# Bias copies and gate loads behind the value slots' loads, the linear-attention gate in fp32r, and the first attention block in another order

## The chip, the core and the metric

The kernel runs on one core of one Trainium2 chip. The metric is the device time of one execution in microseconds, the median of three runs. The engines are TensorE (PE; its weight loads are listed as PEld), VectorE (DVE), ScalarE (ACT), GpSimd (POOL) and SyncE (SP). SP and POOL issue the transfers here, each through a DMA queue of its own.

## The reference

One decoder layer over 1024 tokens of width 1024, in float32. What matters here:

```python
ada = silu(c) @ w_ada + b_ada            # shift1, scale1, gate1, shift2, scale2, gate2
h = rms_norm(x) * (1 + scale1) + shift1
q_a, k_a, v_a, q_g, k_g, v_g, g_out, z_lr = split(h @ w_in)
attn = sliding_window_attention(q_a, k_a, v_a, sinks, rel_bias)    # window 128, 8 heads
log_a = log_sigmoid(z_lr @ w_gate_up + b_gate) / 16                # rank 16 -> 256 columns
o = rms_norm(gla_chunked(q_g, k_g, v_g, log_a)) * gla_norm_g       # chunks of 64, 4 heads
x = x + gate1 * (concat(attn, o * silu(g_out)) @ w_out)
h = rms_norm(x) * (1 + scale2) + shift2
x = x + gate2 * (relu(h @ w_mlp_in) ** 2 @ w_mlp_out)
return rms_norm(x) * final_norm_g
```

## The kernel before

Every engine has its own program, written out by hand in the order in which it runs, and the programs meet at semaphores. Nothing is scheduled automatically, so an engine that waits holds back all that is written behind the wait.

**Products.** A large product is made as three fp32r products of high and low halves (hi·hi, hi·lo, lo·hi). ACT rounds a weight slot to its high half (`split_hi`, line 2017) and DVE subtracts to get the low half (`split_lo`, line 1300). Slots are loaded by SP into `raw`, which has two buffers (`fill`); the load of slot s waits until the low half of slot s-2 is made.

**Order up to the attention.** Slots 0 to 4 are the projections to features (queries, keys, and so on), each 96 matmuls of `stationary_half` (line 716) for slots 1 to 4. Slots 5 and 6 are the value columns of the linear attention (192 matmuls of `wide_pass`, line 935), and slots 7 and 8 its output gate.

**Modulation rows.** Between the feature slots, DVE builds four parts of `ada` that are not needed at once, parts 2 to 5: for each part eight loads of 512 KB (`ada_w`, issued by POOL into a ring of four buffers) and eight DVE operations that multiply and add (`ada_part`, lines 1325 and 1328). PE then sums each part over partitions (`ada`, line 765) behind the slot: part 2 behind slot 1, part 3 behind slot 2, and so on. The rows of parts 2 and 5 are the gates of the two residuals. SP stores each to DRAM (`gate_row_store`) and loads it back on all 128 partitions (`gate_load`, line 490).

**Bias of the attention.** PE makes a row of 384 biases for each head (line 898); SP stores the rows to DRAM, copies them there 128 times (`bias_copies`, 1.5 MB, line 500) and reads the copies back along a falling diagonal into `bias` (line 509).

**Gate of the linear attention.** `z` (rank 16, in four partial copies on four groups of partitions) is copied by ACT, and four float32 matmuls `z_t` by `w_gate` (line 915) give the gate before its bias. They stand between the feature slots and the value slots; POOL loads `w_gate` behind the last `ada_w` load.

**First attention block.** Block 0 (128 tokens) has no predecessor, so its order is written apart from the loop: scores of the first and second half of the heads (`front(0, 0)` and `front(0, 1)`, line 996), scores and turned keys of the linear attention (lines 1011 and 1020), its output gate in two parts (`g_out`), then `gla_out_of(0)` (lines 1044, 1053, 1064) and the turning of the probabilities (line 966). DVE's side has the scaling and maximum of the scores (`scores`), the mask of the linear attention's scores (`gla_mask`), its state (`gla_state_b`) and the division of the probabilities (`normalise`).

Of the kernel before, what the change touches and what calls it, by code (L numbers as in the profile page):

```python
# [31 lines left out]
F32R = mybir.dt.float32r  # L32
I32 = mybir.dt.int32
ACT = mybir.ActivationFunctionType
# [3 lines left out]
P = 128  # L38
# [118 lines left out]
def build(nc, x, c, w_ada, b_ada, w_in, w_gate_up, b_gate, gla_norm_g, attn_sinks, rel_bias,  # L157
# [16 lines left out]
    def at(kib, name, shape, dt=F32):  # L174
        return nc.alloc_sbuf_tensor_at(name, [P, *shape], dt, offset=base + int(kib * KIB))
# [59 lines left out]
    z_t = at(113, "z_t", [T])  # L235
    w_gate = at(134, "w_gate", [GLA_HEADS * DK])
    ada_acc = at(146, "ada_acc", [2, D])
    cum = at(146, "cum", [2, T])
    bias = at(146, "bias", [HEADS, 2 * P])
# [44 lines left out]
    def sem(name):  # L284
        return nc.alloc_semaphore(name)
# [60 lines left out]
    s_gn, s_wg = sem("gla_gain_landed"), sem("w_gate_landed")  # L346
    s_x1_back = (s_ada_b, s_wg)
    s_scaled = s_aff_s

# [9 lines left out]
    RAW_DONE = (7 * LAND, 6 * LAND)  # L359
    FIRST = 32  # L360
    AB_FIRST = 16 * 4 * KT // 4
    BACK_FIRST = (32, 16 * COPIES)
    SQ_FIRST = ROOT_FIRST = RMS_FIRST = 4
    SCALED_FIRST = len(AFF_S)

# [30 lines left out]
    with block:  # L396

        @block.sync
        def _(sp):
# [81 lines left out]
            def gate_row_store(i, part):  # L481

                sp.wait_ge(s_row_copied, part - 1)
                sp.dma_start(bass.AP(tensor=gate_rows, offset=i * D, ap=[[256, 4], [1, 256]]),
                             ada_rows[0:P:COL, part - 2, :]).then_inc(s_row_out, 16)

            def gate_load(i, gate):

                sp.wait_ge(s_row_out, 16 * (i + 1))
# [5 lines left out]
            one_row = bass.AP(tensor=bias_rows, offset=0, ap=[[0, P], [1, HEADS * 384]])  # L495
            for s in range(4):
                fill(SLOT_T + s, (SLOT_T + s) % 2, wide_rows((VG0, GO0)[s // 2], s % 2))
                if s == 0:
                    sp.wait_ge(s_rows_out, 16)
                    sp.dma_start(bias_copies.ap(), one_row).then_inc(s_bias, 16)  # L500
                    gate_load(0, gate1)
            gate_row_store(1, 5)
            sp.wait_ge(s_bias, 16)
# [6 lines left out]
            gate_load(1, gate2)  # L510
            fill(SLOT_O, SLOT_O % 2, out_rows(0, 0))

            def residual(*tiles):
# [98 lines left out]
        def _(pool):  # L612
# [5 lines left out]
            pool.wait_ge(s_ada_first[2 * NCK - 1], 32)  # L618
            pool.wait_ge(s_ada_full, 2)
            for part in range(2, 6):  # L620
                if part in (2, 5):
# [9 lines left out]
            pool.wait_ge(s_ada_used, 4 * KT)  # L631
            pool.memset(w_gate[:, :], 0.0).then_inc(s_set, 1)
            pool.wait_ge(s_set, 5)
            for r in range(COPIES):
                pool.dma_start(w_gate[r * COL:r * COL + RANK, :], w_gate_up[0]).then_inc(s_wg, 16)
            with nc.allow_non_contiguous_dma(reason="128 gains, one a partition"):
                pool.dma_start(gain_col, gla_norm_g[0].rearrange("(p a) -> p a", a=1)).then_inc(s_gn, 16)
# [59 lines left out]
        def _(pe):  # L697
# [3 lines left out]
            def wsl(part, par):  # L701
                return (w_lo if part else w_hi)[:, par, :]
# [46 lines left out]
            def tok_act(a, k, t):  # L749
                return act(a)[:, k, t * P:(t + 1) * P]  # L750

            def ada(part):

                acc = ada_acc[:, part % 2, :]
                if part == 2:
                    pe.wait_ge(s_b_col, 1)
                    pe.wait_ge(s_z_out, 2)
                else:
                    pe.wait_ge(s_row_copied, part - 2)
                if part in (2, 5):  # L760
                    pe.wait_ge(s_ada_sum, 1 if part == 2 else 2)
                else:
                    pe.wait_ge(s_ada_used, (part - 1) * KT)
                for i in range(4):
                    mm = pe.matmul(bank[5][i * COL:(i + 1) * COL, 0:256], ones[:, 0:COL], acc[:, i * 256:(i + 1) * 256],
                                   start=True, stop=True, skip_group_check=True)
                mm.then_inc(s_row_full, 1)
# [138 lines left out]
                                      gks_t[:, 0, (4 * half + t) * P:(4 * half + t + 1) * P], ident[:, :])  # L906
                mm.then_inc(s_full, 1)

            pe.wait_ge(s_z_out, 2)
            pe.wait_ge(s_wg, 16 * COPIES)  # L910
            for tt in range(2):
                for half in range(2):
                    i = 2 * tt + half
                    pe.wait_ge(s_free, G_G + i - 3)
                    pe.matmul(bank[i][:, :], w_gate[:, tt * P:(tt + 1) * P],
                              z_t[:, half * HALF:(half + 1) * HALF], start=True, stop=True).then_inc(s_full, 1)


            def high_first_pass(s, t, b):

                pe.wait_ge(s_hi, s + 1)
                for k in range(4):
                    for i in range(2):
                        pe.matmul(b, tok_act(i, k, t), wsl(0, s % 2)[:, k * HALF:(k + 1) * HALF],
                                  start=(k == 0 and i == 0), stop=False)
                pe.wait_ge(s_lo, s + 1)
                for k in range(4):
                    pe.matmul(b, tok_act(0, k, t), wsl(1, s % 2)[:, k * HALF:(k + 1) * HALF], start=False, stop=False)

            def wide_pass(s, t, b, part, last, ks=range(4)):  # L930

# [137 lines left out]
            pe.wait_ge(s_free, G_T + 6)  # L1069
            pe.wait_ge(s_gate_v, 10)  # L1070
            front(0, 0, first=True)
            pe.wait_ge(s_free, G_O)
            g_out(0, 0)
            front(0, 1, first=True)
            pe.wait_ge(s_row_copied, 4)
            pe.wait_ge(s_ada_col, NCK + 2)
            pe.wait_ge(s_rows, 1)
            gla_scores(0, first=True)
            gla_keys(0)
            g_out(0, 1)  # L1080
            gla_out_of(0)

            for n in range(1, NT):
# [21 lines left out]
            high_first_pass(SLOT_O, 0, bank[O_BANK[0]][:, :])  # L1105
            out_pass(0, 0, 1)
            probs_turned(NT - 1, 0)
            pe.wait_ge(s_st_b, NT)
# [172 lines left out]
        def _(v):  # L1281
# [339 lines left out]

            scores(0, 0, first=True)
            split_lo(SLOT_T + 3, (SLOT_T + 1) % 2)
            v.wait_ge(s_at_full, 1)
            gla_mask(0)
            scores(0, 1, first=True)
            gla_state_b(0)
            normalise(0, 0)
            normalise(0, 1)
            gla_next_state(0)  # L1630
            LINKS = 12
# [39 lines left out]
                split_lo(so, so % 2)  # L1671

            scaled_lo(SLOT_O + 1)
            v.wait_ge(s_gn, 16)
            v.wait_ge(s_gate_in, 16)
            gated_out_slot(2)
            def wide_lo(f):
# [323 lines left out]
        def _(a):  # L2001
# [87 lines left out]
            split_hi(1, 1, None)  # L2089
            a.wait_ge(s_z_full, 1)  # L2090
            for half in range(2):
                a.activation(z_t[:, half * HALF:(half + 1) * HALF], bank[5 + half][:, :], ACT.Copy).then_inc(s_z_out, 1)

            def row_copy(part):
                a.wait_ge(s_row_full, part - 1)
# [2 lines left out]
            for s in range(2, 7):  # L2098
                split_hi(s, s % 2, G_F + 4 * (s - 1))
                if s > 2:  # L2100
                    row_copy(s - 1)

            for tt in range(2):
                a.wait_ge(s_gate_v, 2 * tt + 1)
# [101 lines left out]
            a.wait_ge(s_gn, 16)  # L2206
# [271 lines left out]
```

## Time and profile before

| | |
|---|---|
| median of 3 runs | 1043.59 us (1041.7 to 1044.31) |
| the profiled execution's own time | 1042.2 us |
| its span, first to last instruction | 1040.4 us |
| granted TensorE clock | 0.998 |
| PE busy | 1019.5 us (98%) |
| DVE busy | 697.1 us (67%) |
| ACT busy | 473.4 us (45%) |
| POOL busy | 93.3 us (9%) |

Busy time is the time in which at least one instruction of the engine ran. PE's matmuls overlap, so a matmul that takes 0.39 us is followed by the next after some 0.23 us; what a piece of work on PE takes is read from the starts.

### The profile page before, as it was taken

The page shows a single profiled execution, that of the slowest core. Times are in us where ns is not written, and L with a number is a line of the kernel's source. Part 1 is how long each engine was busy: PE and PEld are TensorE (multiplying, and loading weights), DVE is VectorE, ACT ScalarE, POOL GpSimd, SP SyncE. Part 2 cuts the span into 40 slices and gives each one's busy share as a digit, 9 for nine tenths or more (in the row PEclk, how much of TensorE's full clock was granted, in tenths as well). Part 3 has the DMA queues.
Part 4 walks back from the last instruction along what each step waited for, and adds up shares of the span by engine and source line. Part 5 has one row for each costly group of instructions (what it writes and reads, how often), then busy time and mean ns, then how long its engine had stood idle before and what let it go on. Part 6 is the DMA issues. An engine that isn't in the chain of part 4 may idle for free.

```text
span 1040.4 us, 12983 instructions
## 1 busy us (share of the span) xinstructions
PE 1019.5 (98%) x5023; PEld 818.1 (79%) x5023; DVE 697.1 (67%) x926; ACT 473.4 (45%) x786; POOL 93.3 (9%) x123
## 2 busy tenths in 40 slices
PE   5999999999999999999999999999999999999997
PEld 4677777877777888888888888888888888888885
DVE  4566768788885356997554564563659964478886
ACT  7320012377775104865455455456333334345343
POOL 0111210022322000000000000000331000101100
PEclk9999999999999999999999999999999999999999
DMA  9977841300002723137344444238997332555624
GB/s 333 310 219 255 278 155 41 102 1 2 1 1 82 202 81 139 64 110 268 133 161 158 154 161 146 105 122 288 353 379 251 103 101 81 200 184 169 212 104 162
DMA packets 94356, 165.81 MB, mean 159 GB/s; under 512 B 15547, under 2 KB 44636, under 8 KB 94172
## 3 DMA queue, kind: packets, MB, share of 16 engines
q1 hardware_dynamic: 82412, 122.48, 34.8%
q0 software_dynamic: 11888, 42.55, 11.5%
q8 instruction: 40, 0.66, 0.3%
q14 instruction: 16, 0.13, 0.0%
HBM read 127.23 MB, written 39.34 MB: 160 GB/s over the span
## 4 chain that ended last, share of the span: by engine, by line
PE 90%; DMA 4%; DVE 3%; ACT 1%; SPq 1%; issue 1%; DVEq 0%; ACTq 0%
PE bank L1234 28%; PE bank L1184 26%; PE bank L935 15%; PE bank L716 6%; PE bank L1195 3%; PE bank L840 2%; PE bank L966 2%; PE bank L977 1%; PE bank L999 1%; DMA ada_w<-in_w_ada 1%; DMA ada_chunk<-in_w_ada 1%; PE bank L1053 1%; DMA dn_t<-in_w_mlp_out 1%; PE bank L794 1%; PE bank L1064 1%; DMA raw<-in_w_out 1%
## 5 line engine op out<-in xcount | busy, mean ns | idle before, releaser
L1234 PE MATMUL bank<-dn_hi,hid_hi 128*128 128x512 f32 x448 | 174.3, 389 | 0.0
L1234 PE MATMUL bank<-dn_lo,hid_hi 128*128 128x512 f32 x448 | 174.3, 389 | 0.0
L1234 PE MATMUL bank<-dn_hi,hid_lo 128*128 128x512 f32 x448 | 174.3, 389 | 0.0
L2332 ACT ACTIVATE hid_hi<-hid_raw 128x1024 fp32r<-128x1024 f32 x56 | 58.9, 1052 | 153.1 <-PE bank L1234 153.1
L1813 DVE TENSOR_TENSOR hid_lo<-hid_raw,hid_hi 128x1024 fp32r<-128x1024 f32 x56 | 68.4, 1222 | 84.6 <-ACT hid_hi L2332 84.5
L935 PE MATMUL bank<-w_hi,act_hi 128*128 128x512 f32 x252 | 100.6, 399 | 0.4 <-DVE w_lo L1300 0.2
L935 PE MATMUL bank<-w_hi,act_lo 128*128 128x512 f32 x252 | 98.3, 390 | 0.0
L1680 DVE TENSOR_TENSOR up_lo<-up_raw,up_hi 128x1024 fp32r<-128x1024 f32 x48 | 58.7, 1224 | 58.9 <-ACT up_hi L2225 58.9
L935 PE MATMUL bank<-w_lo,act_hi 128*128 128x512 f32 x252 | 98.1, 389 | 0.0
L1234 PEld LDWEIGHTS bank<-dn_hi,hid_lo 128*128 128x128 f32 x448 | 84.1, 188 | 17.6
L1234 PEld LDWEIGHTS bank<-dn_lo,hid_hi 128*128 128x128 f32 x448 | 84.1, 188 | 17.4
L1234 PEld LDWEIGHTS bank<-dn_hi,hid_hi 128*128 128x128 f32 x448 | 84.1, 188 | 17.3
L1184 PE MATMUL bank<-h_hi_T,up_hi 128*128 128x512 f32 x224 | 87.2, 389 | 0.3 <-ACT hid L2295 0.3
L1184 PE MATMUL bank<-h_hi_T,up_lo 128*128 128x512 f32 x224 | 87.2, 389 | 0.0
L1184 PE MATMUL bank<-h_lo_T,up_hi 128*128 128x512 f32 x224 | 87.1, 389 | 0.0
L2225 ACT ACTIVATE up_hi<-up_raw 128x1024 fp32r<-128x1024 f32 x48 | 50.5, 1058 | 70.0 <-PE bank L1184 55.4
L2017 ACT ACTIVATE w_hi<-raw 128x2048 fp32r<-128x2048 f32 x11 | 21.0, 1913 | 123.5 <-PE bank L716 83.2
L1184 PE MATMUL bank<-h_hi,up_hi 128*128 128x512 f32 x184 | 71.9, 391 | 0.3 <-DVE h_lo L1720 0.3
L1184 PE MATMUL bank<-h_hi,up_lo 128*128 128x512 f32 x184 | 71.6, 389 | 0.0
L1184 PE MATMUL bank<-h_lo,up_hi 128*128 128x512 f32 x184 | 71.6, 389 | 0.0
L657 POOL DMA_DIRECT2D dn_ring<-in_w_mlp_out x24 | 17.4, 728 | 494.0 <-PE bank L1184 395.5
L935 PEld LDWEIGHTS bank<-w_hi,act_hi 128*128 128x128 f32 x252 | 47.3, 188 | 16.3 <-issue 5.9
(272 smaller groups left out, 1951.2 us busy)
## 6 DMA issues: line engine op xcount, KB each, us to landing
hidden_forms<-hid SPq DMA_DIRECT2D x56, 512.0 KB, 3.1
hid_raw<-hidden_forms SPq DMA_DIRECT2D x56, 512.0 KB, 4.0
ada_w<-in_w_ada POOLq DMA_DIRECT2D x32, 512.0 KB, 6.9
up_raw<-in_w_mlp_in SPq DMA_DIRECT2D x32, 512.0 KB, 5.4
dn_ring<-in_w_mlp_out POOLq DMA_DIRECT2D x24, 512.0 KB, 5.9
raw<-in_w_in SPq DMA_DIRECT2D x34, 256.0 KB, 4.7
ada_chunk<-in_w_ada SPq DMA_DIRECT2D x16, 512.0 KB, 8.6
dn_t<-in_w_mlp_out POOLq DMA_DIRECT2D x16, 512.0 KB, 8.3
```

What stands on the lines that cost most here:

```text
L716: mm = pe.matmul(bank[2 * half + m][:, :], w, act(b)[:, k, half * HALF:half * HALF + HALF], start=(n == 0), stop=(n == 3 * KT - 1))
L840: mm = pe.matmul(bank[2 * half + m][:, :], w, act(y)[:, k, half * HALF:half * HALF + HALF], start=(k == 0 and n == 0), stop=(k == KT - 1 a ...
L935: mm = pe.matmul(b, tok_act(i, 4 * part + k, t), wsl(j, s % 2)[:, k * HALF:(k + 1) * HALF], start=(part == 0 and n == 0), stop=(part == 1 ...
L966: mm = pe.transpose(bank[2 + kb][:, h * P:(h + 1) * P], prob[:, 4 * g + h, kb * P:(kb + 1) * P], ident[:, :])
L1184: mm = pe.matmul(b, (up_hi, up_lo)[x][f % 4][:, k, m * P:(m + 1) * P], (h_hi, h_lo)[y][name][:, k, :], start=(UP_STARTS[i] and n == 0), st ...
L1195: return pe.matmul(bank[UP_BANKS[i][m]][:, :], (up_hi, up_lo)[x][i % 4][:, k, m * P:(m + 1) * P], (h_hi, h_lo)[y][name][:, k, :], start=st ...
L1234: mm = pe.matmul(b, (hid_hi, hid_lo)[x][n % 2][:, k, t * P:(t + 1) * P], (dn_hi, dn_lo)[y][n % 2][:, k, :], start=(first and i == 0), stop ...
L1680: v.tensor_tensor(up_lo[f % 4][:, :, :], up_form(f), up_hi[f % 4][:, :, :], ALU.subtract).then_inc(s_wlo, 1)
L1813: v.tensor_tensor(hid_lo[n % 2][:, ks, :], hid_raw[n % 2][:, ks, :], hid_hi[n % 2][:, ks, :], ALU.subtract).then_inc(s_dlo, 1)
L2017: a.activation(w_hi[:, par, :], raw[:, par, :], ACT.Copy).then_inc(s_hi, 1)
L2225: a.activation(up_hi[f % 4][:, :, :], up_form(f), ACT.Copy).then_inc(s_whi, 1)
L2332: a.activation(hid_hi[n % 2][:, ks, :], hid_raw[n % 2][:, ks, :], ACT.Copy).then_inc(s_dhi, 1)
```

## The change

It has three parts.

- **SP's queue.** The copies of the bias rows and the load of the first gate, which stood behind the load of slot 5, and the load of the second gate, which stood behind the reading of the bias, all stand behind the loads of slots 5 to 8 and the store of the second gate's row.
- **The gate in fp32r.** `z` and `w_gate` are split into high and low halves. The four float32 matmuls become twelve fp32r matmuls. ACT's two copies of `z` write the high half (as many as before), DVE makes its low half in two subtractions behind slot 2's `split_lo`; `w_gate` and the gains are loaded ahead of the `ada_w` loads of part 3 (POOL's queue), and ACT and DVE split `w_gate` in one operation each, around the third part of `ada`. PE's sum of part 2 waits for the low half of `z` too, since it writes the bank that `z` is read from.
- **The first block.** PE runs the linear attention's scores and keys ahead of the first part of `g_out`, and the second part of `g_out` multiplies all its high halves first and the low ones last. DVE runs the second half of the scores ahead of the mask, and the first `normalise` ahead of the state.

```diff
-            pe.wait_ge(s_z_out, 2)
-            pe.wait_ge(s_wg, 16 * COPIES)
+            pe.wait_ge(s_z_out, 3)
+            pe.wait_ge(s_z_lo, 3)
...
-                    pe.matmul(bank[i][:, :], w_gate[:, tt * P:(tt + 1) * P],
-                              z_t[:, half * HALF:(half + 1) * HALF], start=True, stop=True).then_inc(s_full, 1)
+                    for n, (w, z) in enumerate(((w_gate_hi, z_hi), (w_gate_hi, z_lo), (w_gate_lo, z_hi))):
+                        mm = pe.matmul(bank[i][:, :], w[:, tt * P:(tt + 1) * P], z[:, half * HALF:(half + 1) * HALF],
+                                       start=(n == 0), stop=(n == 2))
+                    mm.then_inc(s_full, 1)
...
+                if part == 3:
+                    pool.wait_ge(s_z_full, 1)
+                    pool.memset(w_gate[:, :], 0.0).then_inc(s_set, 1)
+                    pool.wait_ge(s_set, 5)
+                    for r in range(COPIES):
+                        pool.dma_start(w_gate[r * COL:r * COL + RANK, :], w_gate_up[0]).then_inc(s_wg, 16)
...
             split_lo(2, 0)
+            for half in range(2):
+                cols = slice(half * HALF, (half + 1) * HALF)
+                v.wait_ge(s_z_out, half + 1)
+                v.tensor_tensor(z_lo[:, cols], bank[5 + half][:, :], z_hi[:, cols], ALU.subtract).then_inc(s_z_lo, 1)
...
             ada_part(2)
             for s in range(1, 5):
+                if s == 2:
+                    v.wait_ge(s_z_out, 3)
+                    v.tensor_tensor(w_gate_lo[:, :], w_gate[:, :], w_gate_hi[:, :], ALU.subtract).then_inc(s_z_lo, 1)
...
             front(0, 0, first=True)
-            pe.wait_ge(s_free, G_O)
-            g_out(0, 0)
-            front(0, 1, first=True)
             pe.wait_ge(s_row_copied, 4)
...
             gla_keys(0)
-            g_out(0, 1)
+            pe.wait_ge(s_free, G_O)
+            g_out(0, 0)
+            front(0, 1, first=True)
+            high_first_pass(SLOT_T + 3, 0, bank[3][:, :], 1, s_sg_full)
             gla_out_of(0)
```

SP's queue before, from the store of the first gate's row to slot 9's load (`raw<-in_w_in` are the value slots, `gate<-gate_rows` the gate loads):

```order
L484 DMA gate_rows<-ada_rows 4x256
L415 DMA raw<-in_w_in 128x512 x4
L500 DMA bias_copies<-bias_rows 128x3072
L490 DMA gate_152<-gate_rows 128x1024
L415 DMA raw<-in_w_in 128x512 x12
L484 DMA gate_rows<-ada_rows 4x256
L509 DMA bias<-bias_copies 128x2x256 x4
L490 DMA gate_153<-gate_rows 128x1024
L415 DMA raw<-in_w_out 64x2x512 x4
```

SP's queue in the change, the same stretch:

```order
L485 DMA gate_rows<-ada_rows 4x256
L416 DMA raw<-in_w_in 128x512 x16
L485 DMA gate_rows<-ada_rows 4x256
L501 DMA bias_copies<-bias_rows 128x3072
L491 DMA gate_155<-gate_rows 128x1024
L491 DMA gate_156<-gate_rows 128x1024
L510 DMA bias<-bias_copies 128x2x256 x4
L416 DMA raw<-in_w_out 64x2x512 x4
```

The copies of the bias and both gate loads moved behind all sixteen transfers of the value slots; nothing else of the queue changed its place.

DVE in the first block before, from the low half of slot 8 on, with the semaphores that each instruction waits for:

```order
L1300 TENSOR_TENSOR w_lo<-raw,w_hi 128x2048 [waits slot_hi]
L1578 COPY_PREDICATED a_mask<-tri,bank 128x2x128 [waits gla_a_full]
L1578 COPY_PREDICATED a_mask<-tri,bank 128x2x128
L1550 SCALAR_TENSOR_TENSOR prob<-bank,bias 128x2x128 [waits scores_full] x2
L1556 TENSOR_REDUCE small<-prob 128x4 [waits scores_read]
L1557 SCALAR_TENSOR_TENSOR small<-small 128x4 [waits vector_own]
L1558 TENSOR_TENSOR small<-small 128x4 [waits vector_own]
L1586 SCALAR_TENSOR_TENSOR state_b<-state_a,small,bank 128x128 [waits gla_ds_full]
L1586 SCALAR_TENSOR_TENSOR state_b<-state_a,small,bank 128x128
L1564 TENSOR_TENSOR small<-small 128x4 [waits exps]
L1565 RECIPROCAL small<-small 128x4 [waits vector_own]
L1567 TENSOR_SCALAR prob<-prob,small 128x256 [waits vector_own]
```

DVE in the first block in the change, from the same instruction on:

```order
L1306 TENSOR_TENSOR w_lo<-raw,w_hi 128x2048 [waits slot_hi]
L1563 SCALAR_TENSOR_TENSOR prob<-bank,bias 128x2x128 [waits scores_full] x2
L1569 TENSOR_REDUCE small<-prob 128x4 [waits scores_read]
L1570 SCALAR_TENSOR_TENSOR small<-small 128x4 [waits vector_own]
L1571 TENSOR_TENSOR small<-small 128x4 [waits vector_own]
L1591 COPY_PREDICATED a_mask<-tri,bank 128x2x128 [waits gla_a_full]
L1591 COPY_PREDICATED a_mask<-tri,bank 128x2x128
L1577 TENSOR_TENSOR small<-small 128x4 [waits exps]
L1578 RECIPROCAL small<-small 128x4 [waits vector_own]
L1580 TENSOR_SCALAR prob<-prob,small 128x256 [waits vector_own]
L1580 TENSOR_SCALAR prob<-prob,small 128x256 x3
L1599 SCALAR_TENSOR_TENSOR state_b<-state_a,small,bank 128x128 [waits gla_ds_full]
```

The mask moved behind the second half of the scores, and the state behind the first division; PE waits for the mask (gla_a_masked) ahead of line 1044 and for the state (state_b_ready) within line 1064.

## Rows read from the trace of the kernel before

**Rows 1.** The page's head and part 1: the span, TensorE's busy time.

```profile
span 1040.4 us, 12983 instructions
...
PE 1019.5 (98%) x5023; PEld 818.1 (79%) x5023; DVE 697.1 (67%) x926; ACT 473.4 (45%) x786; POOL 93.3 (9%) x123
```

**Rows 2.** Timeline of PE, end of slot 2: start, duration, instruction, [idle before].

```profile
107.03 0.39 PE L716 MATMUL bank<-act_hi,w_lo 128*128 128x512 f32 x1
108.94 0.64 PE L765 MATMUL bank<-ada_acc,ones 128*32 128x256 f32 x8 [1.52 <-DVE ada_acc L1328]
```

**Rows 3.** Timeline of PE, end of slot 3.

```profile
131.41 0.39 PE L716 MATMUL bank<-act_hi,w_lo 128*128 128x512 f32 x1
131.73 0.64 PE L765 MATMUL bank<-ada_acc,ones 128*32 128x256 f32 x8
132.30 0.50 PE L716 MATMUL bank<-act_hi,w_hi 128*128 128x512 f32 x1
132.64 0.39 PE L716 MATMUL bank<-act_lo,w_hi 128*128 128x512 f32 x1
```

**Rows 4.** Timeline of DVE, first and last operation of parts 3 and 4.

```profile
88.80 0.73 DVE L1325 TENSOR_SCALAR ada_acc<-ada_w,small 128x1024 f32<-128x1024 f32 x1
...
107.51 1.28 DVE L1328 SCALAR_TENSOR_TENSOR ada_acc<-ada_w,small,ada_acc 128x1024 f32<-128x1024 f32 x1 [1.66 <-DMA ada_w<-in_w_ada]
...
113.30 0.75 DVE L1325 TENSOR_SCALAR ada_acc<-ada_w,small 128x1024 f32<-128x1024 f32 x1
...
123.40 4.06 DVE L1328 SCALAR_TENSOR_TENSOR ada_acc<-ada_w,small,ada_acc 128x1024 f32<-128x1024 f32 x3 [0.57 <-DMA ada_w<-in_w_ada]
```

**Rows 5.** Windows of part 3; last three numbers: clock, DMA share, GB/s.

```profile
88.80:108.80 20.00, 18.62 (x83) 15.07 (x81) 9.74 (x10) 1.29 (x1) 3.69 (x7) 1.00 0.90 317
```

**Rows 6.** DMA issues: size and time to landing.

```profile
bias_copies<-bias_rows SPq DMA_DIRECT2D x1, 1536.0 KB, 11.9
```

**Rows 7.** Timeline of SP's queue: second gate's row, and reading of the bias.

```profile
166.60 0.54 SPq L484 DMA_DIRECT2D gate_rows<-ada_rows  x1
195.67 1.91 SPq L509 DMA_DIRECT2D bias<-bias_copies  x4
```

**Rows 8.** The chain in order of time: slot 1's 96 matmuls.

```profile
62.32 21.77 PE bank L716 x96
```

**Rows 9.** Timeline of PE, the gate's matmuls and the third of the value slots.

```profile
156.05 3.60 PE L915 MATMUL bank<-z_t,w_gate 128*128 128x512 f32 x8
...
159.95 0.39 PE L935 MATMUL bank<-w_hi,act_lo 128*128 128x512 f32 x1
```

**Rows 10.** Timeline of all engines, 79 to 85 us: part 2's end and its sum.

```profile
80.59 1.21 DVE L1333 TENSOR_TENSOR ada_acc<-ada_acc,ada_b 1x1024 f32<-1x1024 f32 x1
...
84.75 0.64 PE L765 MATMUL bank<-ada_acc,ones 128*32 128x256 f32 x8
```

**Rows 11.** Timeline of POOL: issue of the loads of w_gate.

```profile
150.28 1.94 POOL L635 DMA_DIRECT2D w_gate<-in_w_gate_up  x4 [0.29 <-POOL w_gate L632]
```

**Rows 12.** Timeline of DVE: a subtraction from a bank, 512 columns.

```profile
224.47 0.68 DVE L1573 TENSOR_TENSOR act_lo<-bank,act_hi 128x512 f32 x1
```

**Rows 13.** Timeline of all engines, the first block from slot 8's low half on.

```profile
208.49 0.77 DVE L1578 COPY_PREDICATED a_mask<-tri,bank 128x256 f32<-128x256 int32 x2
...
211.39 0.17 DVE L1558 TENSOR_TENSOR small<-small 128x4 f32<-128x4 f32 x1
...
211.59 0.68 PE L1044 MATMUL bank<-gv_tok,gks_tok 64*64 64x128 f32 x16
...
212.36 0.61 DVE L1586 SCALAR_TENSOR_TENSOR state_b<-state_a,small,bank 128x128 f32<-128x128 f32 x2 [0.81 <-PE bank L1044]
...
213.29 1.15 DVE L1567 TENSOR_SCALAR prob<-prob,small 128x256 f32<-128x256 f32 x4
...
214.49 1.10 PE L966 MATMUL bank<-ident,prob 128*128 128x128 f32 x8 [0.52 <-DVE prob L1567]
```

**Rows 14.** Timeline of PE: the second half's probabilities are turned.

```profile
216.77 1.07 PE L966 MATMUL bank<-ident,prob 128*128 128x128 f32 x8
```

More of the change, by code:

```diff
@@ L234, in build @@
     prob = at(134, "prob", [HEADS, 2 * P])
-    z_t = at(113, "z_t", [T])
-    w_gate = at(134, "w_gate", [GLA_HEADS * DK])
+    z_hi, z_lo = at(113, "z_hi", [T], F32R), at(117, "z_lo", [T], F32R)
+    w_gate = at(125, "w_gate", [GLA_HEADS * DK])
+    w_gate_hi, w_gate_lo = at(126, "w_gate_hi", [GLA_HEADS * DK], F32R), at(127, "w_gate_lo", [GLA_HEADS * DK], F32R)
     ada_acc = at(146, "ada_acc", [2, D])
@@ L345, in build @@
     s_vch, s_sch, s_pool = sem("vector_own"), sem("scalar_own"), sem("gpsimd_own")
-    s_gn, s_wg = sem("gla_gain_landed"), sem("w_gate_landed")
+    s_wg, s_z_lo = sem("w_gate_and_gain_landed"), sem("z_and_gate_low")
     s_x1_back = (s_ada_b, s_wg)
@@ L361, in build @@
     AB_FIRST = 16 * 4 * KT // 4
-    BACK_FIRST = (32, 16 * COPIES)
+    BACK_FIRST = (32, 16 * (COPIES + 1))
     SQ_FIRST = ROOT_FIRST = RMS_FIRST = 4
@@ L487, in gate_load @@
             def gate_load(i, gate):
-                sp.wait_ge(s_row_out, 16 * (i + 1))
+                sp.wait_ge(s_row_out, 32)
                 sp.dma_start(gate[:, :], bass.AP(tensor=gate_rows, offset=i * D, ap=[[0, P], [1, D]])).then_inc(s_gate_in, 16)
@@ L497, in _ @@
                 fill(SLOT_T + s, (SLOT_T + s) % 2, wide_rows((VG0, GO0)[s // 2], s % 2))
[L498 to L501, printed above, removed]
             gate_row_store(1, 5)
+            sp.wait_ge(s_rows_out, 16)
+            sp.dma_start(bias_copies.ap(), one_row).then_inc(s_bias, 16)
+            gate_load(0, gate1)
+            gate_load(1, gate2)
             sp.wait_ge(s_bias, 16)
@@ L620, in _ @@
             for part in range(2, 6):
+                if part == 3:
[4 more added lines that the diff above has]
+                        pool.dma_start(w_gate[r * COL:r * COL + RANK, :], w_gate_up[0]).then_inc(s_wg, 16)
+                    with nc.allow_non_contiguous_dma(reason="128 gains, one a partition"):
+                        pool.dma_start(gain_col, gla_norm_g[0].rearrange("(p a) -> p a", a=1)).then_inc(s_wg, 16)
                 if part in (2, 5):
@@ L630, in _ @@
                         .then_inc(s_ada_w[j % 4], 16)
[L631 to L637, printed above, removed]
             pool.wait_ge(s_gate_v, 10)
@@ L757, in ada @@
                     pe.wait_ge(s_z_out, 2)
+                    pe.wait_ge(s_z_lo, 2)
                 else:
@@ L914, in _, with high_first_pass @@
                     pe.wait_ge(s_free, G_G + i - 3)
-                    pe.matmul(bank[i][:, :], w_gate[:, tt * P:(tt + 1) * P],
-                              z_t[:, half * HALF:(half + 1) * HALF], start=True, stop=True).then_inc(s_full, 1)
-            def high_first_pass(s, t, b):
+                    for n, (w, z) in enumerate(((w_gate_hi, z_hi), (w_gate_hi, z_lo), (w_gate_lo, z_hi))):
+                        mm = pe.matmul(bank[i][:, :], w[:, tt * P:(tt + 1) * P], z[:, half * HALF:(half + 1) * HALF],
+                                       start=(n == 0), stop=(n == 2))
+                    mm.then_inc(s_full, 1)
+            def high_first_pass(s, t, b, part, last):
                 pe.wait_ge(s_hi, s + 1)
@@ L923, in high_first_pass @@
                     for i in range(2):
-                        pe.matmul(b, tok_act(i, k, t), wsl(0, s % 2)[:, k * HALF:(k + 1) * HALF],
-                                  start=(k == 0 and i == 0), stop=False)
+                        pe.matmul(b, tok_act(i, 4 * part + k, t), wsl(0, s % 2)[:, k * HALF:(k + 1) * HALF],
+                                  start=(part == 0 and k == 0 and i == 0), stop=False)
                 pe.wait_ge(s_lo, s + 1)
                 for k in range(4):
-                    pe.matmul(b, tok_act(0, k, t), wsl(1, s % 2)[:, k * HALF:(k + 1) * HALF], start=False, stop=False)
+                    mm = pe.matmul(b, tok_act(0, 4 * part + k, t), wsl(1, s % 2)[:, k * HALF:(k + 1) * HALF],
+                                   start=False, stop=(part == 1 and k == 3))
+                if last is not None:
+                    mm.then_inc(last, 1)
             def wide_pass(s, t, b, part, last, ks=range(4)):
@@ L1104, in _ @@
             pe.wait_ge(s_sc_free, 4 * NT)
-            high_first_pass(SLOT_O, 0, bank[O_BANK[0]][:, :])
+            high_first_pass(SLOT_O, 0, bank[O_BANK[0]][:, :], 0, None)
             out_pass(0, 0, 1)
@@ L1623, in _ @@
             split_lo(SLOT_T + 3, (SLOT_T + 1) % 2)
+            scores(0, 1, first=True)
             v.wait_ge(s_at_full, 1)
             gla_mask(0)
-            scores(0, 1, first=True)
+            normalise(0, 0)
             gla_state_b(0)
-            normalise(0, 0)
             normalise(0, 1)
@@ L1673, in _ @@
             scaled_lo(SLOT_O + 1)
-            v.wait_ge(s_gn, 16)
+            v.wait_ge(s_wg, 16 * (COPIES + 1))
             v.wait_ge(s_gate_in, 16)
@@ L2091, in _ @@
             for half in range(2):
-                a.activation(z_t[:, half * HALF:(half + 1) * HALF], bank[5 + half][:, :], ACT.Copy).then_inc(s_z_out, 1)
+                a.activation(z_hi[:, half * HALF:(half + 1) * HALF], bank[5 + half][:, :], ACT.Copy).then_inc(s_z_out, 1)
             def row_copy(part):
@@ L2101, in _ @@
                     row_copy(s - 1)
+                if s == 3:
+                    a.wait_ge(s_wg, 16 * (COPIES + 1))
+                    a.activation(w_gate_hi[:, :], w_gate[:, :], ACT.Copy).then_inc(s_z_out, 1)
             for tt in range(2):
@@ L2205, in _ @@
             a.wait_ge(s_raw[(SLOT_O + 1) % 2], LAND * ((SLOT_O + 1) // 2 + 1))
-            a.wait_ge(s_gn, 16)
+            a.wait_ge(s_wg, 16 * (COPIES + 1))
             a.activation(w_hi[:, (SLOT_O + 1) % 2, :], raw[:, (SLOT_O + 1) % 2, :], ACT.Identity, scale=gain_col)\
```

1 line of the change is left out of this document (removed).

## The prediction

> **What bounds the kernel now.** The page's first part comes first: TensorE (PE) is busy for 1019.5 of 1040.4 us [rows 1]. So only two things can shorten the span by much: less work on PE, or fewer of the 21 us in which it stands. The list of who waited for whom, read for PE alone, names few waits behind the start; the largest is at the end of slot 2, where PE stood 1.52 us for VectorE's (DVE's) `ada_acc` [rows 2], and the next is 0.52 us in the first attention block [rows 13]. I then read the timelines around both, and around the float32 gate, and last the queues of SP and POOL. What the reader is to see: everywhere else PE goes from matmul to matmul, so a microsecond taken away before 217 us is a microsecond of the end, as long as nothing takes its place.
>
> **The queue.** Between the last matmul of slot 2 and the sum of part 3 lie 1.91 us (107.03 to 108.94) [rows 2]; at the end of slot 3, where DVE is in time, the same step takes 0.32 us (131.41 to 131.73) [rows 3]. The stall is thus 1.59 us. What is late is part 3 on DVE: 19.99 us from 88.80 to 108.79, against 14.16 us for the same eight operations of part 4 (113.30 to 127.46), and both end in waits for loads of `ada_w` [rows 4]. In the stretch of part 3 the DMA engines are 90% busy at 317 GB/s [rows 5], and 1.5 MB of it are the bias copies, which took 11.9 us to land [rows 6], with the first gate's load behind them. Both leave this stretch. Part 3 then has what part 4 has, a value slot's load beside it, and should take 14.16 us too: done at 102.96, where PE asks for it at 107.35 (107.03 + 0.32). That leaves 4.39 us of cover. Bounds: nothing gained if the loads stay late, and 1.59, the whole stall, which is the most that can be had there. I take 1.59.
>
> Where do the copies go? In SP's queue they are now issued behind the store of the second gate's row, which was issued at 166.60 to 167.14; with the gains ahead of it this is some 2.2 us earlier, about 164.9. They are needed when the bias is read back, at 195.67 before and 193.5 then [rows 7]. That is 28.5 us for a transfer that took 11.9 in a crowded stretch. The two gates add 1 MB; all 2.6 MB at the 317 GB/s of rows 5 are some 8 us, an estimate from these rows. So the move costs nothing; its cover is some 16 us. Past that, DVE's first scores, and PE behind them, would wait a microsecond for each microsecond.
>
> **The gate in fp32r.** From the first float32 matmul to the third matmul of the value slots lie 3.90 us (156.05 to 159.95) [rows 9]. In the change fourteen fp32r starts lie there. The first after float32 work takes 0.34 us to the next start (132.30 to 132.64) [rows 3], the others 21.77 / 96 = 0.227 us [rows 8]: 0.34 + 13 x 0.227 = 3.29. The gain is 0.61 us. Bounds: 0.72, if the first start costs no more than the others, and nothing, if a half is late.
>
> The halves are cheap but not free. The low half of `z` is two DVE operations from a bank, 0.68 us each [rows 12], ahead of part 2. The ring makes the loads wait for DVE, so they shift along, and part 2's sum ends at 81.80 + 1.36 = 83.16; PE asks for it at 84.75 [rows 10]. Cover: 1.59 us; past it PE would stand for the rest. DVE's delay ends there, since the low half of slot 3 waits for ScalarE (ACT), and ACT for the end of slot 1. The loads of `w_gate` take POOL 1.94 us to issue [rows 11], with the gains and the memset about 3; they now stand ahead of part 3's loads, between the freeing of two buffers. At worst part 3's first load is 3 us later, and it is not asked for before 88.80. The two splits of `w_gate` are shapes that no row has (256 columns): between nothing and the 0.68 of 512 columns; I take half, 0.35 us, on ACT in an idle stretch and on DVE within the 4.39 us behind part 3. None of these reaches PE.
>
> A page of the Trainium skill speaks against this gain. "SBUF — State Buffer" (section "SBUF: two separate sides") states that loads issued by GpSimd need their descriptors written by GpSimd, and that VectorE in a two-port mode locks it out, so that a load seems blocked while the DMA engines idle. By that, the waits of part 3 would come from DVE's own operations, would stay, and the sum would be 1.59 us poorer. The rows go against it as the main cause: part 4 has the same operations in the same queue and is 5.83 us shorter, and in part 3 the DMA engines were at 90%, not idle.
>
> **The first block.** PE gets its independent work (scores and keys of the linear attention) earlier, and can run the high halves of slot 8 before the low ones exist. But it ends at line 1044, which waits for the mask, and the mask now stands behind the second scores. Mask and scores fill DVE from 208.49 to 211.56 [rows 13], in either order; so the mask is ready at about 211.5, where PE stood ready at 211.59 before. Nothing is won to that point, and PE will wait there instead.
>
> What is won lies behind it. DVE used to idle 0.81 us for line 1044 ahead of the state, and then did state and division until 214.44 (212.36 to 213.29 + 1.15), which released PE at 214.49 after a wait of 0.52. Now the division starts at 211.5, and the pair, 2.08 us in either order, is done at about 213.6. PE could have gone on at 213.97; now it waits for the state ahead of its last few matmuls and reaches the turning at 214.1 to 214.2: 0.3 us won. Further on, the second turning stood at 216.77 [rows 14], behind ACT's reading of the first; ACT's second set of exponentials starts as soon as the second maximum is there, some 0.7 us earlier without the mask ahead of it. So up to 0.6 is won there. Bounds for the block: a loss of 0.4, if the second scores come late on PE as well (it reaches them about 0.8 us later, and DVE asks at 208.49), and a gain of 1.0, if no wait is left. I take 0.5.
>
> **Sum.** 1.59 + 0.61 + 0.5 = 2.7 us. The profiled execution took 1042.2 us, which gives 1039.5; the median of the runs shown is 1.4 above that execution, so I say 1040.9. This is 0.26%, and about 0.3% (3.1 us) is what a measurement of this kernel can tell from no change: the forecast lies just inside.
>
> **Rivals.**
> 1. The wait of PE at the end of slot 2 stays, since the loads of part 3 are late for another reason: the lock above, or a ring of four buffers that is too short for them. For: all of DVE's waits there are for loads. Against: part 4's 14.16 us. Left are 0.61 + 0.5: 1042.5. Chance 0.09, most of it not the lock's.
> 2. The block gives nothing or costs its 0.4, since the mask is what is waited for: 1.8 to 2.2 us are left, 1041.4 to 1041.8. For: the same DVE work stands ahead of the mask. Chance 0.14.
> 3. The block's waits all go and the gate gets its bound: 1.59 + 0.72 + 1.0 = 3.3, 1040.3. Against: the mask. Chance 0.09.
> 4. Slower: the bias copies and both gates, now in one stretch, read the same few rows of DRAM 128 times over, and land too late. It decides at 28.5 us from issue to landing; from 31.2 on the gains are eaten, from 34.3 on it is slower by over 0.3%. At three times the 11.9 us seen, 7.2 us would be lost and 1048.1 the time. Against: that transfer was that long in a stretch at 90%, and the new place has a single slot's load. Chance 0.03.
>
> The forecast has 0.65, its own range is 1040.2 to 1041.6. The range reaches to rivals 1 and 3 and takes in that single runs of one kernel lay 2.6 us apart: 1039.2 to 1042.8. Faster by over 0.3%: rival 3, and a third of the forecast, which such a spread carries over the bound, 0.30. Slower: rival 4 and a little of the spread on rival 1, 0.04. Within: 0.66.
>
> **What would show it.** The profile after should have PE start the sum of part 3 0.32 us behind slot 2's last matmul, with DVE's part 3 near 14 us; twelve fp32r matmuls at line 915's successor in about 2.8 us; no PE wait at 84 us; a wait of PE for the mask near 209.3 (211.5 less the 2.2 won before), about half a microsecond long, and none for the division. Slot 9's load and all behind 217 us should be the same work, moved by a constant. The prediction is wrong if part 3 still takes 18 us or more, if PE waits for `ada_acc` at the end of slot 1, or if DVE waits for the bias.

## The result and the profile after

The change made the kernel faster: 1038.93 us median (1038.79 to 1039.33, 6 runs) against 1042.95 us (1041.63 to 1044.31, 6 runs of the kernel before beside it); the ratio is 0.9964, with a 95% interval of 0.9954 to 0.9974. That is 4.0 us where 2.7 was forecast, 0.3 us below the whole range (1039.2 to 1042.8) and 1.3 below the forecast's own (1040.2 to 1041.6). The profiled execution after took 1038.81 us with a span of 1037.0; that of before took 1042.2 with 1040.4.

The sum of part 3 on PE (start, duration, instruction; a wait would stand in brackets), against [rows 2]:

```profile
106.94 0.39 PE L716 MATMUL bank<-act_hi,w_lo 128*128 128x512 f32 x1
107.26 0.64 PE L766 MATMUL bank<-ada_acc,ones 128*32 128x256 f32 x8
```

It starts 0.32 us behind the last matmul of slot 2, as at the end of slot 3 [rows 3]: the wait is gone. DVE's part 3, against [rows 4], and the window of it, against [rows 5] (last three numbers: granted clock, DMA share, GB/s):

```profile
88.72 0.73 DVE L1331 TENSOR_SCALAR ada_acc<-ada_w,small 128x1024 f32<-128x1024 f32 x1
89.55 4.06 DVE L1334 SCALAR_TENSOR_TENSOR ada_acc<-ada_w,small,ada_acc 128x1024 f32<-128x1024 f32 x3
94.62 1.28 DVE L1334 SCALAR_TENSOR_TENSOR ada_acc<-ada_w,small,ada_acc 128x1024 f32<-128x1024 f32 x1 [1.00 <-DMA ada_w<-in_w_ada]
99.06 4.06 DVE L1334 SCALAR_TENSOR_TENSOR ada_acc<-ada_w,small,ada_acc 128x1024 f32<-128x1024 f32 x3 [3.16 <-DMA ada_w<-in_w_ada]
```

```profile
88.80:108.80 20.00, 20.00 (x94) 16.02 (x93) 12.46 (x13) 1.37 (x1) 4.23 (x8) 1.00 0.73 264
```

The eight operations now take 14.40 us (88.72 to 103.12) and the DMA engines are 73% busy. SP's queue shows where the copies went, against [rows 7]: they have 28.1 us (164.86 to 192.96), and took 9.8 to land.

```profile
164.86 0.55 SPq L501 DMA_DIRECT2D bias_copies<-bias_rows  x1
167.44 0.85 SPq L491 DMA_DIRECT2D gate<-gate_rows  x2
192.96 1.91 SPq L510 DMA_DIRECT2D bias<-bias_copies  x4
```

The gate on PE, first and last of its twelve matmuls and the third of the value slots, against [rows 9]:

```profile
154.34 0.48 PE L917 MATMUL bank<-z_hi,w_gate_hi 128*128 128x512 f32 x1
...
156.95 0.39 PE L917 MATMUL bank<-z_hi,w_gate_lo 128*128 128x512 f32 x1
...
157.63 0.39 PE L941 MATMUL bank<-w_hi,act_lo 128*128 128x512 f32 x1
```

It takes 3.29 us (154.34 to 157.63) where it took 3.90. The first block, DVE and PE, against [rows 13, 14]; the last line is the first matmul of the next block, which in the trace of before stood at 221.15:

```profile
208.47 0.76 DVE L1591 COPY_PREDICATED a_mask<-tri,bank 128x256 f32<-128x256 int32 x2
...
210.59 0.60 DVE L1599 SCALAR_TENSOR_TENSOR state_b<-state_a,small,bank 128x128 f32<-128x128 f32 x2
...
211.51 1.14 DVE L1580 TENSOR_SCALAR prob<-prob,small 128x256 f32<-128x256 f32 x4
```

```profile
209.29 0.69 PE L1050 MATMUL bank<-gv_tok,gks_tok 64*64 64x128 f32 x16 [0.62 <-DVE a_mask L1591]
...
211.83 1.09 PE L972 MATMUL bank<-ident,prob 128*128 128x128 f32 x8
...
213.92 1.09 PE L972 MATMUL bank<-ident,prob 128*128 128x128 f32 x8
...
218.42 0.50 PE L941 MATMUL bank<-w_hi,act_hi 128*128 128x512 f32 x1
```

PE waits 0.62 us for the mask and no longer for the division. To the start of block 1 the change has won 2.73 us (221.15 less 218.42) in this pair of executions, where 2.70 was worked out. At the end it is 3.38, from small waits further on that one execution has and the other has not (at slot 10's weights, at the first product behind `hid`).

So the traces agree with the forecast's sum, and the times do not: between the two profiled executions lie 3.4 us, between the medians 4.0. What the kernel before loses in most of its executions, and had not lost in the profiled one, is the question (71 of the 101 runs of it that stand beside the experiments below took longer than the profiled 1042.2 us).

### The profile page after: what moved, and what is told of

It reads as the page before. It is cut to its first block, busy times and chain, and to the rows that moved or that the text cites. A ratio compares the mean times of both kernels' runs of the same rounds, so it can differ in the third digit from the quotient of the medians.

```text
span 1037.0 us, 12996 instructions
## 1 busy us (share of the span) xinstructions
PE 1019.2 (98%) x5027; PEld 820.3 (79%) x5027; DVE 698.0 (67%) x929; ACT 473.5 (46%) x787; POOL 93.1 (9%) x123
## 4 chain that ended last, share of the span: by engine, by line
PE 94%; DVE 2%; SPq 2%; DMA 1%; ACT 1%; issue 0%; DVEq 0%
PE bank L1240 29%; PE bank L1190 27%; PE bank L941 16%; PE bank L716 8%; PE bank L1201 3%; PE bank L841 2%; PE bank L972 2%; PE bank L983 1%; PE bank L1005 1%; DMA ada_chunk<-in_w_ada 1%; PE bank L1059 1%; SPq L408 1%; PE bank L1070 1%; PE bank L1136 1%; PE bank L1050 0%; PE bank L795 0%
## 5 line engine op out<-in xcount | busy, mean ns | idle before, releaser
L941 PE MATMUL bank<-w_hi,act_hi 128*128 128x512 f32 x248 | 98.4, 397 | 0.0
```

The lines of the kernel that those rows point to most:

```text
L941: mm = pe.matmul(b, tok_act(i, 4 * part + k, t), wsl(j, s % 2)[:, k * HALF:(k + 1) * HALF], start=(part == 0 and n == 0), stop=(part == 1 ...
```

## The experiments

**Which part gives how much.** Theory A: the wait at the end of slot 2 has another length in each execution. Rival B: it is the late loads behind 218 us that vary. Four kernels have one part of the change each, or two.

```diff
 e1_queue:       only SP's queue: bias copies and both gate loads behind the value slots' loads
 e2_gate:        only z, w_gate in fp32r halves, their loads and splits early
 e3_block:       only the first block's order on PE and DVE
 e4_gate_block:  e2 and e3 together, the queue as before
```

> The kernel before with the SP queue's part alone (bias copies and both gate loads behind the value slots' loads). Theory A, that the wait of TensorE at the end of slot 2 is of another length in each execution while the bias copies run beside part 3's loads (1.6 us in the profiled one, more in others): 2.2 to 3.0 us faster than before in the median, and its own runs within 1 us of each other, where those of before lay 2.7 us apart. Rival B, that the runs of before differ in the waits for slot 10's load and for the first weights of the last product, which no part of the change touches: 1.6 us faster, runs 2 us or more apart. In both the wait at the end of slot 2 is gone from the profile.

> The kernel before with the fp32r gate alone. Theory A and rival B: 0.7 us faster, too little to tell from no change by the time alone; from the starts in the profile 0.6 to 0.7 us less between the end of the turned keys and the value slots. Theory A: its runs lie as far apart as those of before (2 us or more), since the bias copies stand where they stood. Rival B: the same spread.

> The kernel before with the first block's order alone. Both theories: 0.4 us faster, read from the starts in the profile (the wait for the division goes, a wait of some 0.6 us for the mask comes). Theory A: runs 2 us or more apart, as before.

> The change without the queue's part: fp32r gate and block's order, bias copies where they stood before. Theory A: 1.0 to 1.2 us faster than before and 2.5 to 3.0 slower than the change, runs 2 us or more apart, a wait of 1 us or more at the end of slot 2. Rival B: 1.1 us faster than before and 1.6 slower than the change plus what its late loads happen to cost, with as wide a spread as every other version has.

Measured, beside 1043.01 us (35 runs, 1041.47 to 1047.26) of the kernel before: e1 1040.32, ratio 0.9974 (0.9963 to 0.9985), ten of its twelve runs inside 0.8 us; e2 1042.95, 0.9994 (0.9986 to 1.0003); e3 1042.37, 0.9998 (0.9987 to 1.0010); e4 1042.93, 0.9997 (0.9987 to 1.0007). The queue alone gives 2.7 us in the medians (1.6 to 3.9 by the interval) where 1.59 was taken, and it takes most of the spread away; the gain is where A has it. Of the other three the intervals are as wide as what was to be found, and the expected 0.4 to 1.2 us are not seen in the medians. On PE's starts they are there: from the turned keys to the value slots e2 needs 0.69 us less, from the value slots to block 1 e3 needs 0.40 less, and from the one to the other e4 needs 1.10 less. But their profiles show the wait for `ada_acc` at 2.31, 2.12 and 2.13 us, longer than the 1.52 of [rows 2]. Why the wait is of another length in each execution was not tested.

**Which transfer.** e6 and e7 make one of the two moves each. Rival C: not the copies are late, but the first gate's load.

```diff
 e6:
                 if s == 0:
-                    sp.wait_ge(s_rows_out, 16)
-                    sp.dma_start(bias_copies.ap(), one_row).then_inc(s_bias, 16)
                     gate_load(0, gate1)
             gate_row_store(1, 5)
+            sp.wait_ge(s_rows_out, 16)
+            sp.dma_start(bias_copies.ap(), one_row).then_inc(s_bias, 16)
 e7: the copies stay, both gate_load calls stand behind gate_row_store(1, 5)
```

> The kernel before with one move: the bias copies (1.5 MB) are issued behind the value slots' loads; the two gates' loads stay where they were. Theory A (the bias copies take the DMA engines away from part 3's loads): the wait at the end of slot 2 goes, or nearly so, and the time is that of the whole queue part, 1040 to 1040.8 us, with nearly all executions inside 1 us. Rival C (the first gate's load, 0.5 MB that starts behind the copies, is what is late): the wait stays near 1.5 us or falls by less than 1 us, and the time is above 1041.5.

> The kernel before with the other move: the two gates' loads are issued behind the value slots' loads; the bias copies stay beside part 3. Theory A: the wait at the end of slot 2 stays between 1 and 2.5 us, and the time is within 0.5 us of the kernel before, with a spread of 2 us or more. Rival C: the wait goes and the time is 1040 to 1040.8.

Beside 1042.95 us (22 runs): e6 1040.30, ratio 0.9979 (0.9970 to 0.9988); e7 1040.75, 0.9975 (0.9966 to 0.9984). Of A, both expectations of e7 (a wait of 1 us or more, the time of before) failed; of C, that of e6 did, and in e7 the time came while the wait did not go. Either move alone gives most of the gain. In e7 part 3 still takes 18.96 us (88.80 to 107.76), as the copies are still beside it, and PE waits 0.5 us; in e6 it takes 15.2. The prize does not grow with the bytes taken away. In these two it comes when part 3 ends about where PE asks for it, and a wait of half a microsecond is left at most.

**The block: can PE's new order do without the wait for the mask?** e5 gives DVE its order of before (mask, second scores, state, division); e8 also sets the division's two small operations ahead of the state; e9 also sets ScalarE's copies of the silent gate's bank ahead of the second exponentials. e10 is the changed kernel once more.

```diff
 e5, DVE:                                 e9, ACT:
-            scores(0, 1, first=True)     +            silu_copy(0)
             v.wait_ge(s_at_full, 1)                   exps(0, 1)
             gla_mask(0)                  -            silu_exp(0)
+            scores(0, 1, first=True)     +            silu_exp(0, copied=True)
+            gla_state_b(0)
             normalise(0, 0)
-            gla_state_b(0)
```

> The changed kernel with VectorE's order of before in the first attention block (mask first, state ahead of the division); TensorE keeps the new order. If the 0.62 us that TensorE waits for a_mask in the changed kernel is its last wait there: the mask is ready by 207, and that wait goes. The state's operands come from TensorE at 209.3, so the division ends at 211.5, where TensorE asks for it at 211.2: 0.3 us come back. Sum 0.3 us faster than the changed kernel, 1038.6. Rival: the division then comes so late that the whole 0.62 returns and nothing is gained.

> As the last kernel, but the two small operations of the first division stand ahead of the state, in the time in which VectorE would wait for TensorE. Expected: the division ends at 211.1 and TensorE waits for neither mask nor division; 0.6 us faster than the changed kernel, 1038.3. Rival: another wait of that block takes its place, and it is within 0.3 us of the changed kernel.

> The last kernel (mask first, division's small operations ahead of the state) with ScalarE's two copies of the silent gate's bank in the first block ahead of the second half's exponentials. Theory (ScalarE's g_copy, which stands behind the exponentials that VectorE's late scores release, is what TensorE waits for there): that 0.7 us wait goes, the exponentials end 0.6 us later, and the second division is just in time; block 1 begins 0.36 us earlier than in the changed kernel, and the time is 0.3 to 0.4 us below that of the changed kernel beside it. Rival: the second division is now late and takes the gain; no difference.

> The changed kernel once more, for the kernel ahead of it to stand against on one chip. Theory A: its executions lie inside 1.5 us, with a median of 1038.7 to 1039.4, and TensorE does not wait for ada_acc. If its first median was luck: above 1039.8.

e5 1039.50, e8 1039.31, e9 1038.69, e10 1038.97 (1038.68 to 1039.10); ratios to the kernel before 0.9968, 0.9966, 0.9959 (0.9943 to 0.9975) and 0.9960 (0.9944 to 0.9976). The wait for the mask goes in all three. The expected gain (0.3, 0.6, and 0.3 to 0.4 us) is not shown: on PE's starts from the value slots to block 1, e5 and e8 lose 0.40 us against the changed kernel, and e9 wins 0.14. PE's waits in e5 say why (total, times, longest):

```profile
PE bank L972 <- DVE prob L1580: 0.5, 1, 0.5
PE bank L972 <- ACT g_copy L2174: 0.4, 1, 0.4
```

With the mask ahead of the second scores, ACT gets its second exponentials 0.6 us later, and behind them stands the copy that frees a bank for PE. In e9 that copy is early, and PE waits 0.48 us for `prob_t` instead. The block is a ring of DVE, ACT and PE in which each order that was tried has waits of its own of 0.3 to 0.7 us. e9 is the fastest median of all, 0.28 us below e10 on the same chip, but its runs (1038.51 to 1040.01) overlap those of e10: no version that beats the changed kernel was shown.

**The kernel before, profiled again.** Two more executions of it, unchanged.

> The kernel before, one more profiled execution. Theory A: its wait for ada_acc at the end of slot 2 is not 1.52 us again, it lies between 1 and 4 us, and the rest of its time follows it: the time less this wait is 1040 to 1041 us. Rival B: the wait is again 1.4 to 1.7 us, and what the time has above that of the first profiled execution (1042.2) is found in waits behind 218 us.

> The kernel before, another profiled execution. As for the one ahead of it; theory A expects a third length of the wait, and again 1040 to 1041 us without it.

The sum behind the wait, in e11 and then in e12:

```profile
109.39 0.64 PE L765 MATMUL bank<-ada_acc,ones 128*32 128x256 f32 x8 [1.93 <-DVE ada_acc L1328]
108.60 0.64 PE L765 MATMUL bank<-ada_acc,ones 128*32 128x256 f32 x8 [1.11 <-DVE ada_acc L1328]
```

The waits were 1.93 and 1.11 us and the times 1043.90 and 1042.32. Less the wait that is 1042.0 and 1041.2, and 1040.7 for the first one: the length of the wait alone is not enough, so A as stated fails. B fails for e11, which has no larger waits behind 218 us. e12 does have one, 0.89 us for `hid` where the first one waits 0.31; but it gains 0.46 at other points there, so most of its 0.5 above the first one stays open. What e11 has is in the windows behind its wait; the second line is the same window of the execution that the prediction read:

```profile
110.00:114.00 4.00, 4.00 (x14) 3.15 (x12) 4.00 (x5) 0.38 (x1) 0.07 (x1) 0.57 0.60 207
```

```profile
110.00:114.00 4.00, 4.00 (x20) 3.29 (x19) 4.00 (x4) 0.02 (x1) 0.00 (x0) 1.00 0.43 143
```

The granted clock (third number from the right) is 0.57 in e11 and 1.00 in the other: part of the time TensorE ran at 1.2 instead of 2.4 GHz. In all profiles in hand the clock of this window was 1.00 behind waits of 0.5, 1.11 and 1.52 us, and 0.57 to 0.62 behind 1.93, 2.12, 2.13 and 2.31. Elsewhere, between 20 and 1032 us, no profile has a fall: every other stretch of 4 us has 0.97 or more. This is theory D: behind a longer wait TensorE runs for a while at the lower clock, and this is what the slow executions lose. Rival S: only the wait's own length counts.

**The wait set by hand.** Into e1, which has no wait there, a wait of set length is put: PE waits for VectorE to multiply behind slot 2's last copy. e15 fills most of the long wait with matmuls whose result the sum overwrites; e16 does so in the kernel before.

```diff
 e14, DVE and PE, at s == 2 (e13 has the widths (1024,), and PE waits for 2):
+    for i, width in enumerate((1024, 1024, 256)):
...
+        v.tensor_scalar(ada_acc[:, 0, 0:width], ada_acc[:, 1, 0:width], 2.0, None, ALU.mult).then_inc(s_ada_sum, 1)
...
+    pe.wait_ge(s_ada_sum, 4)
     ada(s + 1)
 e15 (8, ahead of e14's wait), e16 (5, in the kernel before), PE:
+    pe.wait_ge(s_row_copied, 1)
+    for i in range(8):
+        pe.matmul(bank[5][:, :], act(0)[:, 0, 0:P], act(0)[:, 0, 0:HALF], start=True, stop=True)
```

> The kernel with the queue part alone, and at the end of slot 2 an added wait: TensorE waits for VectorE to multiply 128x1024 once behind its copy of slot 2's last bank. The wait should be 1.4 to 1.6 us. Theory D (a longer wait there is followed by a stretch at the lower granted clock, a shorter one is not; this is what made the kernel before slower than its profiled execution): the granted clock stays at 1.00, and the time is that of the queue part alone plus the wait, 1041.7 to 1042.0. Rival S (only the wait itself counts): the same.

> The same with three multiplications (128x1024, 128x1024, 128x256) in the added wait: 2.4 to 2.8 us. Theory D: the granted clock falls to some 0.5 to 0.6 in the 4 us behind the wait, as in the three profiled executions with waits of 1.93 to 2.31 us, and that costs another 1.5 to 1.9 us: 1044.2 to 1045. Rival S: 1042.7 to 1043.1.

> The same long wait, but TensorE runs eight more fp32r matmuls (8 x 0.227 = 1.8 us, into the bank that the sum then overwrites) ahead of waiting. Theory D: the time until the sum is the same, but the clock stays at 1.00, and the time is 1042.6 to 1043.1, 1.5 to 1.9 us below the kernel ahead of it. Rival S: the same time as the kernel ahead of it, within 0.3 us.

> The kernel before with five more fp32r matmuls (1.1 us) between slot 2 and the wait for ada_acc; nothing else is changed. Theory D: in those executions in which the wait was long the clock no longer falls: the median is 0.4 to 1 us below that of the kernel before, about 1042.1, and hardly an execution is above 1043. Rival S: the time of the kernel before, within 0.3 us, with its spread.

Beside 1042.46 us (33 runs, 1041.14 to 1046.86): e13 1041.69 (1041.17 to 1042.68), e14 1043.37 (1042.32 to 1045.12), e15 1042.50 (1042.31 to 1043.31), e16 1042.35 (1041.81 to 1043.02). e13, with a wait of 1.38 us and a clock of 1.00 behind it, stands 1.37 above e1 (on another chip), as both theories have it. Now e14 on PE, and then e15; the last line of each is the sum behind the next slot:

```profile
109.72 0.68 PE L764 MATMUL bank<-ada_acc,ones 128*32 128x256 f32 x8 [2.44 <-DVE ada_acc L1468]
110.33 0.79 PE L715 MATMUL bank<-act_hi,w_hi 128*128 128x512 f32 x1
110.92 0.63 PE L715 MATMUL bank<-act_lo,w_hi 128*128 128x512 f32 x1
111.35 0.63 PE L715 MATMUL bank<-act_hi,w_lo 128*128 128x512 f32 x1
...
134.11 0.64 PE L764 MATMUL bank<-ada_acc,ones 128*32 128x256 f32 x8
```

```profile
107.15 1.98 PE L902 MATMUL bank<-act_hi 128*128 128x512 f32 x8
109.75 0.64 PE L764 MATMUL bank<-ada_acc,ones 128*32 128x256 f32 x8 [0.63 <-DVE ada_acc L1471]
110.32 0.50 PE L715 MATMUL bank<-act_hi,w_hi 128*128 128x512 f32 x1
110.66 0.40 PE L715 MATMUL bank<-act_lo,w_hi 128*128 128x512 f32 x1
...
132.60 0.64 PE L764 MATMUL bank<-ada_acc,ones 128*32 128x256 f32 x8
```

Both reach the sum at the same time. Behind it e14 starts a matmul every 0.43 us until 113.5, e15 every 0.23, with a clock of 0.57 and 1.00 in the window from 110 to 114; the two profiled executions took 1044.24 and 1042.31. So 1.9 us lie between an empty wait and a filled one of the same length: in this pair D holds, and S fails. The fall itself costs 1.51 of them (134.11 against 132.60); another 0.25 is a wait for `hid` that e14's execution has and e15's has not.

The medians are closer, 0.87 us apart: e15's is near what D said (1042.6 to 1043.1), and e14's lies between the two theories (1044.2 or more, 1043.1 or less). e14's times fall into two heaps, four of eleven at 1042.32 to 1042.67, where e15 lies, and five at 1044.17 to 1045.12, with two between. The wait is the same by construction, so I take it that the clock fell in some executions and not in others; the first heap has no profile, and this is argued, not shown. e16 is mixed: its spread is 1.2 us where the kernel beside it has 5.7, and only one run in eleven is above 1043, where thirteen of 33 of the other are. But the median is only 0.11 us lower, where D said 0.4 to 1 and S nothing; 20 of the 33 runs beside it were below 1043 anyway.

A rule bears on this: the Trainium skill, "TensorE: Matmul & The Clock Gate", section "What's actually happening", states that a gate ahead of TensorE passes all of the clock's pulses or half of them, by how busy the engine has been, and that its watch does not begin with the kernel, so that one kernel meets it at different points. The rows agree on the two levels (0.43 us from start to start against 0.23); the second half would explain e14's two heaps, and no run here shows it.

## Why the prediction missed

**The queue: mechanism right, size wrong.** The sum of part 3 starts 0.32 us behind slot 2, and part 3 takes 14.40 us where 14.16 was taken from part 4. The step that failed is the worth, "1.59, the whole stall, which is the most that can be had there". That is the stall of one execution, and no bound on the worth. e1 puts it at 2.7 us of the median: besides a wait that varies from 1.11 to 1.93 us in three executions, a fall of the clock behind the longer ones, a term that the sum did not have. Of the 101 runs of the kernel before that stood beside e1 to e16, 44 took over 1043 us; if those are the ones with a fall (these runs have no profile), and it costs the 1.5 us on the starts of e14 against e15, that is 0.7 us on the mean (44 / 101 x 1.5), an estimate, which with 1.5 us of wait, the mean of the three, gives 2.2 of the 2.7. The rest is open; it is within e1's interval.

**The offset: wrong.** "The median of the runs shown is 1.4 above that execution, so I say 1040.9" carried the distance of before over to after. This is the other side of the same fault: the runs shown were 1041.70, 1043.59 and 1044.31 us, the profiled one 1042.2. Part of the 1.4 was the draw of three runs: with three more the median of before is 1042.95, 0.75 above that execution. That the rest was largely what the change removes fits the narrow spread of e1 and of the changed kernel, but single runs without a profile do not show it. The twelve runs of the changed kernel lie within 0.65 us (1038.68 to 1039.33), and its profiled execution is 0.1 from its median. 1039.5, the sum without the offset, would have been nearer.

**The copies' new place: right.** SP issues them at 164.86 (forecast 164.9), and reads the bias at 192.96 (193.5). Nothing waits for it.

**The gate: right.** 3.29 us were forecast and 3.29 measured; the whole interval up to the value slots gained a little more than the 0.61, as the shift before it is 1.63 and behind it 2.32. The halves of `z` stand ahead of part 2 without a wait at its sum.

**The lock of descriptors by VectorE** (the Trainium skill, "SBUF — State Buffer", section "SBUF: two separate sides"), rival 1's first reason: with the same DVE operations and the same loads by GpSimd, part 3 went from 19.99 to 14.40 us when other transfers left its stretch (14.43 in e1, where nothing else was changed). The traces go against it as the cause here.

**The block: nearly.** The wait for the mask near 209.3 was forecast "about half a microsecond long" and is 0.62 at 209.29; none for the division, as said; 0.40 us were won where 0.5 was taken.

**Behind 217 us: "moved by a constant" missed.** Another 0.65 us come from there in this pair (3.38 less 2.73). Waits for slot 10's weights and for `hid` come and go between executions (for `hid` 0.31, 0.34 and 0.89 us in three of the kernel before, none in two of the changed one), and were priced at nothing. e1's profile has one too (0.25 us for `hid`) though its runs lie close together, so they are unlikely to be what the offset was.

## What to carry over

Before a wait in a profile is priced, compare that execution with the other times of the same kernel: where these spread by more than the wait, the wait or its consequence may be what spreads, and a change that removes it then removes the offset as well. Price a wait of TensorE in the midst of dense matmuls by two rows, its own length and the granted clock behind it; where it can't be removed, a few matmuls of no use ahead of it can keep the clock, as they did in e15's profile. And where several transfers together make a load late by little, moving any one of them may do.

## What was not expected of the hardware

The granted clock fell behind waits of 1.93 to 2.44 us (until 113.5 us in e14), in the five profiles that have one, and in none of those with up to 1.52; a filled wait of the same length left it at 1.00. The copies that read a few rows 128 times over landed in 11.9 to 13.6 us beside part 3's loads (eight profiles), and in 9.8 to 11.0 behind the value slots' loads, with the gates' loads behind them (nine profiles), 8.7 without those (e6).
